# Normed rows turned amid the keys' projection, and the operand sums of the seven-product blocks formed in another order

### What is the reference?

```python
h = h + memory_cross_attention(rmsnorm(h, norm_xa[layer]), memn, xa_wq[layer], xa_wk[layer],
                               xa_wv[layer], xa_wo[layer])

def memory_cross_attention(h, memn, wq, wk, wv, wo):
    q = (h @ wq).reshape(bsz, length, XA_HEADS, XA_HEAD_DIM)       # 4 heads of 256
    k = (memn @ wk).reshape(bsz, m, XA_HEADS, XA_HEAD_DIM)
    v = (memn @ wv).reshape(bsz, m, XA_HEADS, XA_HEAD_DIM)
    s = jnp.einsum('blhd,bmhd->bhlm', q, k) * XA_HEAD_DIM ** -0.5
    p = jax.nn.softmax(s, axis=-1)
    o = jnp.einsum('bhlm,bmhd->blhd', p, v).reshape(bsz, length, D_MODEL)
    return o @ wo
```

### What does the change do?

In the cross-attention the 32 transposes of the normed rows go from behind the keys' projection into it: tiles 0 and 1 after the first bank of the first weight block, tiles 2 and 3 after the second. `dve_early` is split: the sums of the value weights stay ahead of the queries, those of the memory rows (`memory_sums`) go between the two blocks of queries, and so does `third_sums` of the output projection. In the values' products the sum written over `right(0, 0)` is formed ahead of `s3` and `s4`, as soon as the first product is out, and the third product waits only for it. The third token sum gets a name of its own (`t3`); no caller gives it a place of its own. Elsewhere, semaphores of the two mixers are shared under common names with a base each; their waits are the same.

```diff
--- before.py
+++ after.py
@@ -351,9 +351,9 @@
             if i + 2 < n:
                 scale(i + 2)

-    def pe(self, pe):
-        k = self.k
-        for i in range(self.n):
+    def pe(self, pe, tiles=None):
+        k = self.k
+        for i in range(self.n) if tiles is None else tiles:
             pe.wait_ge(self.hn, self.hn0 + i + 1)
             for half in range(2):
                 bank, free = k.R.fill()
@@ -524,8 +524,9 @@
         product(self.left(0, 0), self.right(0, 0))
         pe.wait_ge(self.sums, self.s0 + 6)
         product(self.s2, self.second)
+        pe.wait_ge(self.sums, self.s0 + 8)
+        product(self.left(1, 0), self.right(0, 0))
         pe.wait_ge(self.sums, self.s0 + 10)
-        product(self.left(1, 0), self.right(0, 0))
         product(self.s3, self.right(0, 1))
         product(self.left(0, 1), self.right(1, 0))
         product(self.s4, self.right(1, 1))
@@ -533,23 +534,24 @@
         product(self.left(1, 1), self.right(1, 0))
         k.W.owed += 2

-    def dve_early(self, dve, kT_done):
+    def step(self, dve, dst, x, y, op):
+        dve.tensor_tensor(dst, x, y, op).then_inc(self.sums, 1)
+
+    def weight_sums(self, dve):

         for _, full, got in self.blocks:
             dve.wait_ge(full, got)
-
-        def step(dst, x, y, op):
-            dve.tensor_tensor(dst, x, y, op).then_inc(self.sums, 1)
-
         for p in (0, 2):
-            step(self.right(0, 1, p, 2), self.right(1, 1, p, 2), self.right(0, 1, p, 2), ALU.subtract)
+            self.step(dve, self.right(0, 1, p, 2), self.right(1, 1, p, 2), self.right(0, 1, p, 2), ALU.subtract)
         for n, p in enumerate((0, 2)):
             dve.wait_ge(self.sums, self.s0 + n + 1)
-            step(self.second[:, p:p + 2, :], self.right(0, 1, p, 2), self.right(0, 0, p, 2), ALU.add)
+            self.step(dve, self.second[:, p:p + 2, :], self.right(0, 1, p, 2), self.right(0, 0, p, 2), ALU.add)
+
+    def memory_sums(self, dve, kT_done):
         dve.wait_ge(*kT_done)
-        step(self.left(1, 0), self.left(1, 0), self.left(1, 1), ALU.add)
+        self.step(dve, self.left(1, 0), self.left(1, 0), self.left(1, 1), ALU.add)
         dve.wait_ge(self.sums, self.s0 + 5)
-        step(self.s2, self.left(1, 0), self.left(0, 0), ALU.subtract)
+        self.step(dve, self.s2, self.left(1, 0), self.left(0, 0), ALU.subtract)

     def dve(self, dve):
         k, v = self.k, self.v
@@ -559,21 +561,20 @@
             dve.wait_ge(k.R.full, n)
             return bank

+        def free(ins):
+            ins.then_inc(k.R.free, 1)
+            dve.wait_ge(k.R.free, k.R.stored(k.R.emptied))
+
+        dve.wait_ge(k.R.free, k.R.stored(k.R.emptied))
+        bank = full()
+        for p in (0, 2):
+            dve.tensor_tensor(self.right(0, 0, p, 2), self.right(1, 1, p, 2), self.second[:, p:p + 2, :],
+                              ALU.subtract).then_inc(self.sums, 1)
+        dve.tensor_copy(self.held, bank)
+        free(dve.tensor_copy(v[:, 0, 0:512], bank))
         dve.wait_ge(self.sums, self.s0 + 6)
         dve.tensor_tensor(self.s3, self.left(1, 1), self.s2, ALU.subtract).then_inc(self.sums, 1)
         dve.tensor_tensor(self.s4, self.left(0, 1), self.s2, ALU.subtract).then_inc(self.sums, 1)
-
-        def free(ins):
-            ins.then_inc(k.R.free, 1)
-            dve.wait_ge(k.R.free, k.R.stored(k.R.emptied))
-
-        dve.wait_ge(k.R.free, k.R.stored(k.R.emptied))
-        bank = full()
-        dve.tensor_copy(self.held, bank)
-        free(dve.tensor_copy(v[:, 0, 0:512], bank))
-        for p in (0, 2):
-            dve.tensor_tensor(self.right(0, 0, p, 2), self.right(1, 1, p, 2), self.second[:, p:p + 2, :],
-                              ALU.subtract).then_inc(self.sums, 1)
         free(dve.tensor_tensor(self.held, self.held, full(), ALU.add))
         bank = full()
         dve.tensor_tensor(v[:, 1, 512:1024], self.held, bank, ALU.add)
@@ -594,9 +595,10 @@

     JOBS = 7

-    def __init__(self, k, uT, sums, second, third, held):
+    def __init__(self, k, uT, sums, second, third, held, own=None):
         self.k, self.uT, self.held = k, uT, held.rearrange("p (a t) -> p a t", a=2)
         shape = lambda x: x.rearrange("p (k t) -> p k t", k=4)
+        self.t3 = self.right(0, 1) if own is None else shape(own)
         self.t1, self.t2, self.t4 = (shape(x) for x in sums)
         self.s2, self.s3 = shape(second), shape(third)
         self.tokens, self.tokens0 = k.reserve("token_sums", 4)
@@ -636,7 +638,7 @@
         product(self.left(n, 1, 0), self.t1)
         pe.wait_ge(self.columns, self.columns0 + 4 * n + 4)
         product(self.left(n, 0, 1), self.right(1, 1))
-        product(self.s3, self.right(0, 1))
+        product(self.s3, self.t3)
         pe.wait_ge(self.tokens, self.tokens0 + 4)
         product(self.left(n, 1, 1), self.t4)
         k.W.owed += 1
@@ -647,8 +649,8 @@
             dve.wait_ge(self.tokens, self.tokens0 + n)
             dve.tensor_tensor(dst, x, y, op).then_inc(self.tokens, 1)

-        step(0, self.right(0, 1), self.right(1, 1), self.right(0, 1), ALU.subtract)
-        step(1, self.t2, self.right(0, 1), self.right(0, 0), ALU.add)
+        step(0, self.t3, self.right(1, 1), self.right(0, 1), ALU.subtract)
+        step(1, self.t2, self.t3, self.right(0, 0), ALU.add)
         step(2, self.t1, self.right(1, 1), self.t2, ALU.subtract)
         step(3, self.t4, self.right(1, 0), self.t2, ALU.subtract)

@@ -764,8 +766,9 @@
                                        self.memT[:, c, :], start=c == 0, stop=c == KD - 1)
                         k.W.first(mm)
                 mm.then_inc(k.A.full, 1)
+                if n == 0:
+                    self.norm.pe(pe, (2 * pair, 2 * pair + 1))
             k.W.owed += 1
-        self.norm.pe(pe)
         pe.wait_ge(k.R.free, k.R.all())
         for n in range(2):
             self.queries.pe(pe, n)
@@ -850,12 +853,13 @@
         dve.wait_ge(k.R.free, k.R.stored(k.R.emptied))
         self.queries.column_sums(dve, 0)
         self.queries.token_sums(dve)
-        self.values.dve_early(dve, (k.A.full, self.a0 + 4))
+        self.values.weight_sums(dve)
         for n in range(2):
             self.queries.dve(dve, n, lambda r, c: self.qT[:, 4 * n + 2 * r:4 * n + 2 * r + 2, 256 * c:256 * c + 256])
             if n == 0:
                 self.queries.column_sums(dve, 1)
-        self.out.third_sums(dve)
+                self.values.memory_sums(dve, (k.A.full, self.a0 + 4))
+                self.out.third_sums(dve)

         first = self.a0 + 4
         for i in range(NT):
...
@@ -1651,14 +1655,15 @@
         self.ea = k.at(9984, 16)
         self.gsum = k.at(10000, 8)
         s = lambda n: k.sem(f"ssd_{n}")
-        self.pads, self.conv, self.silu = s("pads"), s("convolved"), s("silu")
+        for_rows = lambda what, n: k.reserve(f"rows_{what}", n)[0]
+        self.pads, self.conv, self.silu = for_rows("padded", 2), for_rows("convolved", 12), for_rows("silu", 12)
         self.dte_in, self.dte_out, self.dt_ready = s("softplus_in"), s("softplus_out"), s("decay_ready")
         self.dt_first = s("exponents_ready")
         self.cexp = s("cum_exp")
         self.g_ready, self.w_ready, self.x_ready = s("segments_in"), s("weights_ready"), s("x_scaled")
-        self.gated, self.sums, self.roots, self.normed = s("gated"), s("sums"), s("roots"), s("normed")
+        self.gated, self.sums, self.roots, self.normed = for_rows("gated", 4), s("sums"), for_rows("roots", 1), s("normed")
         self.state_ready = s("state_ready")
-        self.sq_free, self.z_ready = s("means"), s("z_ready")
+        self.sq_free, self.z_ready = for_rows("means", 1), s("z_ready")
...
@@ -2308,7 +2318,7 @@
         k = self.k

         def turned(t):
-            pe.wait_ge(self.silu, 12 * hf + t + 1)
+            pe.wait_ge(self.silu, self.silu0 + 12 * hf + t + 1)
             self.four(pe, k.R, lambda out, i: pe.transpose(out, self.sil[:, t % 2, i * P:(i + 1) * P], k.c("ident")))

         for t in range(12):
...
```

More of the change, by code:

```diff
@@ L560, in full @@
             return bank
-        dve.wait_ge(self.sums, self.s0 + 6)
-        dve.tensor_tensor(self.s3, self.left(1, 1), self.s2, ALU.subtract).then_inc(self.sums, 1)
-        dve.tensor_tensor(self.s4, self.left(0, 1), self.s2, ALU.subtract).then_inc(self.sums, 1)
         def free(ins):
@@ L576, in dve @@
                               ALU.subtract).then_inc(self.sums, 1)
+        dve.tensor_copy(self.held, bank)
+        free(dve.tensor_copy(v[:, 0, 0:512], bank))
+        dve.wait_ge(self.sums, self.s0 + 6)
+        dve.tensor_tensor(self.s3, self.left(1, 1), self.s2, ALU.subtract).then_inc(self.sums, 1)
+        dve.tensor_tensor(self.s4, self.left(0, 1), self.s2, ALU.subtract).then_inc(self.sums, 1)
         free(dve.tensor_tensor(self.held, self.held, full(), ALU.add))
@@ L2202, in __init__ @@
         s = lambda n: k.sem(f"gdn_{n}")
-        self.pads, self.conv, self.silu = s("pads"), s("convolved"), s("silu")
```

(32 more changed lines are left out.)

### Where does the old version spend its time?

How to read it: one execution, slowest core, us unless ns; L and a number is a source line. 1 busy time by engine, 2 the same in 40 slices (tenths; PEclk the granted TensorE clock), 3 DMA queues, 4 the chain that set the end, 5 groups by cost and what they waited for, 6 DMA issues and landing times.

```text
span 2622.8 us, 27181 instructions
## 1 busy us (share of the span) xinstructions
PE 2443.2 (93%) x10416; PEld 1357.2 (52%) x10416; DVE 1097.7 (42%) x1815; ACT 533.3 (20%) x1066; POOL 238.2 (9%) x185
## 2 busy tenths in 40 slices
PE   7999798997999999988899799989999889999997
PEld 3444447743444444444874486654575434444443
DVE  2234744554333333245543554456255533333333
ACT  1121301102111111133221322074001111111112
POOL 0004200001000000002531353000000100000000
PEclk9999999998999999989999899989999999999998
DMA  5210204113999999930001001102220359999995
GB/s 216 96 65 32 102 11 160 65 64 126 423 415 415 417 419 417 377 129 33 1 33 64 32 1 46 52 1 112 90 103 32 117 226 418 419 418 411 418 418 204
DMA packets 35712, 498.14 MB, mean 190 GB/s; under 512 B 3888, under 2 KB 3888, under 8 KB 5808
## 3 DMA queue, kind: packets, MB, share of 16 engines
q1 hardware_dynamic: 34944, 494.40, 45.9%
q0 software_dynamic: 688, 2.62, 0.3%
HBM read 494.91 MB, written 2.10 MB: 189 GB/s over the span
## 4 chain that ended last, share of the span: by engine, by line
PE 86%; DVE 8%; ACT 3%; issue 2%; POOL 1%; DMA 0%; DVEq 0%; ACTq 0%; POOLq 0%
PE bank L1187 17%; PE bank L406 9%; PE bank L1206 9%; PE bank L1729 6%; PE bank L2283 6%; PE bank L1133 5%; PE bank L2367 5%; PE bank L625 5%; PE bank L2293 3%; PE bank L1221 2%; PE bank L1222 2%; PE bank L763 2%; PE bank L1781 2%; PE bank L520 1%; PE bank L1147 1%
## 5 line engine op out<-in xcount | busy, mean ns | idle before, releaser
L1187 PE MATMUL bank<-weights,arena 128*64 128x512 f32 x2048 | 445.0, 592 | 1.6 <-DVE arena L1234 1.6
L1187 PEld LDWEIGHTS bank<-weights,arena 128*64 128x64 f32 x2048 | 146.1, 137 | 294.1 <-issue 292.0
L1206 PE MATMUL bank<-weights,arena 128*64 128x512 f32 x1024 | 233.4, 598 | 0.0
L406 PE MATMUL bank<-weights,arena 128*128 128x512 f32 x480 | 208.1, 594 | 3.8 <-DVE arena L2070 1.7
L1253 DVE TENSOR_TENSOR h<-h,bank 128x512 f32<-128x512 f32 x256 | 174.9, 687 | 63.1 <-PE bank L1222 58.9
L1242 DVE TENSOR_TENSOR arena<-arena,bank 128x512 f32<-128x512 f32 x32 | 22.0, 688 | 375.2 <-PE bank L1187 375.2
L2283 PE MATMUL bank<-arena,weights 128*128 128x512 f32 x384 | 168.6, 593 | 0.0
L1729 PE MATMUL bank<-arena,weights 128*128 128x512 f32 x384 | 167.2, 593 | 1.2 <-DVE arena L346 1.2
L406 PEld LDWEIGHTS bank<-weights,arena 128*128 128x128 f32 x480 | 91.0, 191 | 118.1 <-issue 115.3
L1206 PEld LDWEIGHTS bank<-weights,arena 128*64 128x64 f32 x1024 | 67.8, 136 | 127.2 <-issue 127.2
L625 PE MATMUL bank<-arena,weights 128*128 128x256 f32 x512 | 115.1, 384 | 9.7 <-DVE weights L681 7.1
(11 more groups left out here) (428 smaller groups left out, 3343.0 us busy)
## 6 DMA issues: line engine op xcount, KB each, us to landing
weights<-in_moe_w_gate SPq DMA_DIRECT2D x64, 2048.0 KB, 11.5
weights<-in_moe_w_up SPq DMA_DIRECT2D x64, 2048.0 KB, 15.3
weights<-in_moe_w_down SPq DMA_DIRECT2D x64, 2048.0 KB, 10.5
weights<-in_od_w_in SPq DMA_DIRECT2D x11, 2048.0 KB, 8.2
weights<-in_ev_w_in SPq DMA_DIRECT2D x8, 2048.0 KB, 18.2
weights<-in_xa_wk SPq DMA_DIRECT2D x4, 2048.0 KB, 8.9
weights<-in_xa_wq SPq DMA_DIRECT2D x4, 2048.0 KB, 12.2
weights<-in_xa_wv SPq DMA_DIRECT2D x4, 2048.0 KB, 15.1
```

Of the source, the lines that this page charges most:

```text
L406: mm = pe.matmul(bank, left[:, j, a * P:(a + 1) * P], right(j), start=j == 0, stop=j == self.half - 1)
L1187: mm = pe.matmul(bank[e * CAP:(e + 1) * CAP, :], self.xsT[:, c, e * CAP:(e + 1) * CAP], wt[:, c, :], start=c == 0, stop=c == KD - 1)
L1206: mm = pe.matmul(k.banks[4 + n][e * CAP:(e + 1) * CAP, :], self.hT[:, m, e * CAP:(e + 1) * CAP], wt[:, m, n * 512:(n + 1) * 512], start=m ...
```

### How long did it take before?

| | |
|---|---|
| device time, median of 3 runs | 2625.16 us (2624.74 to 2625.79) |
| the profiled execution, its own time | 2624.67 us |
| span of the profile | 2622.8 us |
| PE busy | 2443.2 us, 93% |
| DVE busy | 1097.7 us, 42% |
| ACT busy | 533.3 us, 20% |
| chain that ended last | PE 86%, DVE 8%, ACT 3%, issue 2%, POOL 1%, DMA 0% |
| mean granted clock of TensorE | 0.969 |

### What was expected?

The prediction took TensorE to bound both cross-attention stages, with the gain coming from its idle time there. Its terms, 2 x (2.9 + 3.5 + 1.5) + 1.7 = 17.5 us, gave 2607.6 us, range 2603.5 to 2612.5.

### Faster or slower?

Faster: a run takes 0.87% less time than it did.

The kernel after takes 2603.61 us (median of 4 executions, 2600.45 to 2605.21) against 2625.29 us before: 21.7 us less, a measured ratio of 0.9913 with a 95% interval of 0.9901 to 0.9925 (the two medians alone give 0.9917). The profiled execution took 2605.21 us, so it is the slowest of the four; its span is 2603.0 us against 2622.8.

The account below looks back on a forecast made before the run.

Parts of the forecast that it names:

- Turned rows cost TensorE no wait: Keys' projection: normed rows 0 and 1 are scaled 3.3 us in, before its first bank is done at about 7 us.
- Queries 2.9 us earlier per stage: Queries' first product starts 6.7 us after the projection; 3.8 us of that is the 32 transposes, so 2.9 us goes.
- Fifth product 3.5 us: Queries' fifth product no longer waits for VectorE's sum L681, as VectorE works during the projection's second half: 3.5 us per stage.
- the values' third product 1.5 us per stage: Values' third product needs only two more sums after the first product, done about 1 us before the second ends: 1.5 us.
- VectorE's load between the query blocks just holds: Moved sums add about 3.8 us; VectorE needs some 11.5 us before the next block's fifth product, about 13.8 us in.
- The strongest way to a slower kernel: Inside the queries, third_sums waits for output weights over 10 us late; two 10 us stalls make 2628 us; slower 0.02.
- The half-speed stretch, 1.7 us once: After the second stage's 3.5 us gap the granted clock is 0.72 for 6 us; without the gap 1.7 us returns.
- The sum, 17.5 us: Both cross-attention stages: 2 x (2.9 + 3.5 + 1.5) + 1.7 = 17.5 us gained, to 2607.6 us; MoE keeps its length.

### Why the gain was larger than forecast

**The main cause.** The kernel gained 21.7 us (2625.3 to 2603.6), and turning the normed rows inside the keys' projection is what did most of it. With that alone the kernel took 2606.8 us, 19.8 us less than the kernel before beside it; its trace has 16.3 us of that in the two cross-attention stages, where the whole change has 19.9 us. It does two things in each of the two stages. The queries begin 3.4 us sooner after the projection's start (31.2 us against 34.6), because the rows' transposes no longer wait in turn for VectorE's scaling and evictions. And VectorE forms its operand sums in the second half of the projection, so the idle time of 3.54 us ahead of the queries' fifth product is gone; queries to scores takes 49.4 us against 53.3. In the second stage the clock adds 1.7 us to that. The rest is the order of the values' sums, 1.8 us per stage (with the old order put back the kernel took 2607.2 us, 3.6 us more). The sums moved between the two query blocks are worth nothing that shows (2607.2 us with them and 2606.8 us without, both with the values' old order).

**Turned rows cost TensorE no wait: held.** I expected the first two rows to be scaled well before the first bank of the projection is done. They were done at 408.65 us and first wanted at 412.36; the second pair had no wait either.

**Queries 2.9 us earlier per stage: right mechanism, too small.** It was 3.4 us. I took the gain from the end of the projection's row (27.89 us) and charged the 32 transposes with twice the 1.91 us of a row of 16. Both lengths hold the tail of a last matmul that the next work overlaps: after the change the 16 transposes push the projection back by 414.10 - 412.36 = 1.74 us, not 1.91.

**Fifth product 3.5 us and the values' third product 1.5 us per stage: right mechanism, too small.** They were 3.8 and 1.8 us (queries to scores gained 3.9, of which 0.1 belongs to the wait ahead of the queries). I had priced both at the idle time that the profile notes. A matmul of 256 columns is drawn 379 ns long, while a run of them starts one every 216 ns (27.89 us for 128 of them, the last one's tail included). So about 0.16 us of each last matmul is shown as busy before an idle time begins, and if there were no wait the next one would start in it; the 16 matmuls behind the gap took 3.72 us in place of 3.62 as well. That makes 3.54 + 0.16 + 0.10 = 3.8 us, and the values' gap shows the same: 1.54 us on the page, 1.8 us in all. The Trainium skill, "TensorE: Matmul & The Clock Gate", sections "Single matmul latency" and "Back-to-back issue gap", gives (398 + N) / 2.4 ns and N / 2.4 + 2.5 ns at full clock for a bf16 matmul of N columns; an estimate from these two is a difference of 163 ns whatever N is, and the trace of this float32 kernel agrees, 379 - 216 = 163 ns. The Trainium skill, "Perfetto Trace Analysis", section "Tensor Engine Instruction (MATMUL, LD_WEIGHTS)", says besides that TensorE's reported end is computed from the size of the instruction, not observed. What the traces show is that starts add up: they give 19.9 us for two stages, and the spans differ by 19.8.

**VectorE's load between the query blocks just holds: held.** In the second block the sum that the fifth product waits for was done about 2.4 us before that product began (2.3 forecast). With 6.1 us of sums between the blocks in place of 3.8 (all six of the values', in the kernel before, without `third_sums`) it was done 0.2 us before. The strongest way to a slower kernel, `third_sums` stalling on late weights, did not occur: `third_sums` ran without a wait right behind the memory sums.

**The half-speed stretch, 1.7 us once: held.** In the kernel before, TensorE's clock fell to 1.2 GHz for part of the 6 us behind the 3.5 us gap of the second stage (granted clock 0.72), and in a second trace of that kernel again; behind the same gap of the first stage it stayed at 2.4 GHz in both. With the gap gone, or cut to 2.2 us, it did not fall (granted clock 1.00).

**The sum, 17.5 us: the step that failed is the size of its terms.** In the traces the two stages give 19.9 us. The earlier start of the queries was put at 2.9 us per stage and was 3.4 (3.5 with the 0.1 above), the fifth product at 3.5 and was 3.8, the values at 1.5 and were 1.8: 2.4 us missing over both stages. That alone moves the forecast from 2607.6 to about 2605.2 us, which is what the profiled execution took. The other three took 2603.7, 2603.5 and 2600.45 us at mean granted clocks of 0.971, 0.971 and 0.973, against 0.970. So about 2 us of the measured 21.7 come from shorter half-speed stretches elsewhere in the kernel, for which I had put nothing but the width of the range. That this is what they are is read from two traces of the kernel after, not from all its executions: a stretch untouched by the change took 79.4 us at a clock of 0.85 in one and 77.7 us at 0.89 in the other, and the cross-attention stages took the same time in both. The lower end of the range, 2603.5 us, is 0.1 us below the median; the measured ratio puts the time at 2602.3 us (0.9913 x 2625.2), outside. In all traces the half-speed stretches lie at nearly the same places and differ in length; what sets the length in a given execution, these runs don't show. With the rows turned late and all else as after, a trace had 4.0 us from them, with only the values' sums put off 3 us.

**The parts overlap.** Turning late but keeping the new order left 2.21 us of the 3.54 us gap, and putting all the values' sums behind the first query block removed it with no rows turned early. The gap was only VectorE's queue, and either way clears it; what turning gives on top, and nothing else tried here did, is the 3.4 us of the earlier queries.

### What carries over to other kernels?

Cost a gap on TensorE from the start of the matmul before it to the start of the one behind it, less the steady pace, and add what the matmuls behind it lose: here each gap was worth 0.2 to 0.3 us more than the idle time noted, which over the ten gaps that went was 2.4 us on 15.8. When an engine with its own order of work (here VectorE) holds up another, look for a long stretch in which it has nothing to do (25 us under the projection) and for the earliest place from which its inputs can come; that one move was worth more (16.3 us in the trace) than moving sums to a later place inside the busy stretch (9.3 us). And test overlapping parts alone: the moved memory and third sums looked useful in the diff and added nothing once the rows were early.

### What did the runs show of the hardware?

The same matmuls in stretches that no edit touches took up to 2 us more or less from one execution to the next (79.4 us at a granted clock of 0.85, 77.7 us at 0.89; 389.1 and 387.2 us up to the first cross-attention), and the mean clock of one kernel's four executions ranged from 0.970 to 0.973, with 2605.21 and 2600.45 us at the ends. That is over a fifth of the gain studied here. The stretches at half speed are not scattered: eight traces of six kernels have them at nearly the same places, and the one behind the fifth product's gap came in both traces of the kernel before. What moves is their length: the three ahead of the first cross-attention came to 23.9 us in five traces and 20.5 us in three, and the time up to that stage was 1.5 us shorter on average in the three.
